# Depthwise convolution of a Conformer branch: 4 taps x 32 channels per matmul against 8 taps x 16 channels for two time phases

## The edit

A matmul of the convolution now holds 8 shifts of 16 channels in its rows and gives 16 channels of even and of odd tokens in its 32 output columns; it runs over 256 columns (one of each token pair), and 4 of them add up the taps. The number of matmuls stays 256 for each block. The gated input `U` is written with even and odd tokens apart; a shifted copy is then 16 partitions with one run of 2172 elements, 64 copies for each block in place of 32 (in block 0, 40 by GpSimd and 24 by ScalarE, all behind the last gating). The output has channels and time phases mixed over the partitions, so ScalarE evicts in halves with two biases, SiLU writes to `BAM`, and 16 DMA copies turn it back to `BA` ahead of the `co` products.

```diff
             def conv(b):
-                    if f % 4 == 0:
+                    if f == 0:
                         if b == 0:
-                            pe.wait_ge(ur0_here[f // 4], 256)
+                            pe.wait_ge(ur0_here, 640)
+                            pe.wait_ge(ur1_here, 384)
                         else:
-                            pe.wait_ge(ur_here[f // 4], 256 * b)
+                            pe.wait_ge(ur_here, 1024 * b)
                     bk = take(key)
-                    for kq in range(8):
-                        for g in range(4):
-                            ins = pe.matmul(bk[32 * g:32 * g + 32, :], lhsT=W[:, (f % 2) * 32 + g * 8 + kq, :],
-                                            rhs=UR[f // 4][:, f % 4, g, 4 * kq:4 * kq + 512], start=kq == 0, stop=kq == 7)
+                    for gg in range(2):
+                        for kq in range(4):
+                            for q in range(4):
+                                g = 2 * q + gg
+                                ins = pe.matmul(bk[32 * q:32 * q + 32, 256 * gg:256 * gg + 256], lhsT=W[:, (f % 2) * 32 + g * 4 + kq, :],
+                                                rhs=UR[:, f, g, 4 * kq:4 * kq + 256], start=kq == 0, stop=kq == 3)
...
+        def ur_rows(i):
+            g, j = i // 8, i % 8
+            n, lo = 11264 + 2176 * g, 2176 * (j % 2) + j // 2
+            return RX[16 * j:16 * j + 16, n:n + 2172], UM[16 * g:16 * g + 16, lo:lo + 2172]
...
-                act.activation(out=Y32[:, f, :], in_=bank(key)[:], func=AF.Identity, bias=pc("cdb", f)).then_inc(c_y, 1)
+                for gg in range(2):
+                    hs = slice(256 * gg, 256 * gg + 256)
+                    ins = act.activation(out=Y32[:, f, hs], in_=bank(key)[:, hs], func=AF.Identity, bias=pc("cdb", 2 * f + gg))
+                ins.then_inc(c_y, 1)
...
+            act.wait_ge(*P.freed(("cv", 0, 7)))
+            for i in range(40, 64):
+                act.dma_start(out=ur_rows(i)[0], in_=ur_rows(i)[1]).then_inc(ur1_here, 16)
...
             for half in range(2):
                 for tt in range(2 * half, 2 * half + 2):
...
                     h_store(0, tt)
-                if half == 0:
-                    pool.wait_ge(*cast_done(6))
-                pool.wait_ge(*P.freed(("cv", 0, 3 + 4 * half)))
-                for k in range(16):
-                    g, tap = k // 4, k % 4
-                    pool.dma_start(out=UR[half][32 * tap:32 * tap + 32, :, g, :],
-                                   in_=U[32 * g:32 * g + 32, 4 * half:4 * half + 4, tap:tap + 540]).then_inc(ur0_here[half], 16)
+            pool.wait_ge(halo_u, 1)
+            pool.wait_ge(cw_made, 4)
+            pool.wait_ge(*cast_done(6))
+            pool.wait_ge(*P.freed(("cv", 0, 7)))
+            for i in range(40):
+                pool.dma_start(out=ur_rows(i)[0], in_=ur_rows(i)[1]).then_inc(ur0_here, 16)
...
+            def conv_turn(b, i):
+                if i == 0:
+                    sp.wait_ge(c_silu, 8 * (b + 1))
+                q, gg, ph = i // 4, i // 2 % 2, i % 2
+                r0, r1 = 32 * q + 16 * gg, 32 * q + 16 * ph
+                sp.dma_start(out=BAF[r0:r0 + 16, 2048 * ph:2048 * ph + 2048],
+                             in_=XFS[r1:r1 + 16, 2048 + 2048 * gg:4096 + 2048 * gg]).then_inc(ba_here, 16)
...
-                if name[0] in ("ug", "uv") and name[1] >= 3 and b + 1 < nblk:
-                    k = 2 * (name[1] - 3) + (name[0] == "uv")
-                    for i in range(2 * k, 2 * k + 2):
+                if name[0] in ("ug", "uv") and name[1] >= 2 and b + 1 < nblk:
+                    k = 2 * (name[1] - 2) + (name[0] == "uv")
+                    for i in range(64 * k // 18, 64 * (k + 1) // 18):
                         shift_copy(b + 1, i)
```

More of the change, by code:

```diff
@@ L100, in _pcol @@
     PCOLS[name] = (sum(v[1] for v in PCOLS.values()), n)
-for _n, _w in [("bg", 16), ("cdw", 256), ("cdb", 8), ("clg", 8), ("clb", 8), ("bco", 8), ("gng", 16),
+for _n, _w in [("bg", 16), ("cdb", 16), ("clg", 16), ("clb", 16), ("bco", 8), ("gng", 16),
                ("fdw", 44 * 3), ("fdb", 44), ("zs", 8), ("epsx", 8), ("invf", 1), ("eps", 1), ("halfpi", 1)]:
@@ L110, in _vec, with _mixed, _conv_taps, _ident @@
     return np.ascontiguousarray(np.asarray(v, np.float32).reshape(-1, 128).T)
+def _mixed(v):
+    a = np.asarray(v, np.float32).reshape(8, 4, 2, 16).transpose(1, 3, 0, 2)
+    return np.stack([a, a], axis=1).reshape(128, 16)
+def _conv_taps(cw):
+    z = np.zeros((1, 1024), np.float32)
+    w = np.concatenate([z, cw, z])
+    j = np.arange(8)[:, None, None]
+    g = np.arange(4)[None, :, None]
+    p = np.arange(2)[None, None, :]
+    a = w[8 * g + j - p + 1].reshape(8, 4, 2, 8, 8, 16)
+    return np.ascontiguousarray(a.transpose(0, 5, 3, 4, 1, 2).reshape(128, 512))
+def _ident():
+    e = np.eye(128, dtype=np.float32)
+    ph = (np.arange(128) // 16) % 2
+    m = (ph[:, None] == ph[None, :]).astype(np.float32) / 1024
+    return np.ascontiguousarray(np.concatenate([e, m], axis=1))
 def _consts():
@@ L145, in _pack_params @@
     put("bg", _vec(np.asarray(inp["b_gate"][0]).reshape(-1)))
[L146 to L151, removed]
+    put("cdb", _mixed(inp["conv_dw_b"][0]))
+    put("clg", _mixed(inp["conv_ln_g"][0]))
+    put("clb", _mixed(inp["conv_ln_b"][0]))
     put("bco", _vec(inp["b_conv_o"][0]))
@@ L235, in build_nc @@
         MK = sb("MK", [128, H, 256], F32)
-        IDB = sb("IDB", [128, 128], BF16)
-        ID4 = sb("ID4", [128, 32], BF16)
-        ONB = sb("ONB", [128, 128], BF16)
+        IDT = sb("IDT", [128, 256], BF16)
+        ID16 = sb("ID16", [128, 16], BF16)
         NEGH = sb("NEGH", [128, 2], F32)
@@ L260, in build_nc @@
         PS = [ps("PS%d" % i, [128, 512], F32) for i in range(8)]
[L262 to L265, removed]
+        IDB, ONB = IDT[:, 0:128], IDT[:, 128:256]
+        RET, XFS = RX[:, 0:23296], RX[:, 23296:33536]
+        SBF = XFS[:, 0:2048].rearrange("p (s d e) -> p s d e", s=2, d=2)
+        XB = XFS[:, 2048:6144].rearrange("p (t c) -> p t c", t=4)
+        BAM = XFS[:, 2048:6144].rearrange("p (g f t) -> p f g t", g=2, f=8)
+        FC = XFS[:, 6144:10240].bitcast(F32).rearrange("p (s t) -> p s t", s=4)
+        BAF = BA[:].rearrange("p f t -> p (f t)")
+        BAV = BAF.rearrange("p (s f t) -> p f s t", s=2, f=8)
+        U = UM[:].rearrange("p (s f i) -> p f s i", s=2, f=8)
+        UA = UM[:].rearrange("p (a i) -> p a i", a=16)
         MIX = UM[:, 0:4096].rearrange("p (f t) -> p f t", f=8)
@@ L304, in build_nc @@
         CWB = FRB.rearrange("p (n c) -> p n c", c=32)
+        CWS = FRB.rearrange("p (n c) -> p n c", c=16)
+        MEAN, RSTD = ST[:, 0, 0:256], ST[:, 1, 0:256]
         ZH = ZHT[:, :].rearrange("p (c t) -> p c t", c=44)
@@ L357, in build_nc @@
         cg_made, halo_u = sem("cg_tanh"), sem("halo_u")
-        ur0_here = [sem("ur0_here%d" % i) for i in range(2)]
-        ur_here = [sem("ur_here%d" % i) for i in range(2)]
+        ur0_here, ur1_here, ur_here, ba_here = sem("ur0_here"), sem("ur1_here"), sem("ur_here"), sem("conv_out_turned")
         ys_made, qs_made = sem("conv_y_sum"), sem("conv_square_sum")
@@ L545, in conv_stats @@
                         bk = take(key)
-                        pe.matmul(bk[:], lhsT=ONB[:], rhs=X, start=True, stop=True).then_inc(P.full_sem(key), 1)
+                        for gg in range(2):
+                            ins = pe.matmul(bk[:, 0:256], lhsT=ONB, rhs=X[:, 256 * gg:256 * gg + 256], start=gg == 0, stop=gg == 1)
+                        ins.then_inc(P.full_sem(key), 1)
                     return
@@ L553, in conv_stats @@
                     for f in range(8):
-                        ins = pe.matmul(bk[:], lhsT=ONB[:], rhs=X[:, f, :], start=f == 0, stop=f == 7)
+                        for gg in range(2):
+                            ins = pe.matmul(bk[:, 0:256], lhsT=ONB, rhs=X[:, f, 256 * gg:256 * gg + 256], start=f + gg == 0, stop=f + gg == 8)
                     ins.then_inc(P.full_sem(key), 1)
@@ L857, in conv_out @@
                         act.wait_ge(h_gone[tt], 16)
-                act.activation(out=SQS[b == 0][:, f, :], in_=bank(key)[:], func=AF.Square, bias=pc("cdb", f)).then_inc(P.free_sem(key), 1)
+                for gg in range(2):
+                    hs = slice(256 * gg, 256 * gg + 256)
+                    ins = act.activation(out=SQS[b == 0][:, f, hs], in_=bank(key)[:, hs], func=AF.Square, bias=pc("cdb", 2 * f + gg))
+                ins.then_inc(P.free_sem(key), 1)
             def conv_mean(b):
@@ L872, in conv_silu @@
                     act.wait_ge(c_norm, 8 * b + f + 1)
-                    act.activation(out=BA[:, f, :], in_=Y32[:, f, :], func=AF.Silu, bias=pc("clb", f), scale=pc("clg", f)).then_inc(c_silu, 1)
+                    for gg in range(2):
+                        n = 2 * f + gg
+                        ins = act.activation(out=BAM[:, f, gg, :], in_=Y32[:, f, 256 * gg:256 * gg + 256], func=AF.Silu,
```

(38 more changed lines are left out.)

84 lines of the change are left out of this document (47 added, 37 removed).

## The program it belongs to

```python
u = cv * jax.nn.sigmoid(cg)                       # [16, 2048, 1024]
u = causal_depthwise_conv(u, conv_dw_w, conv_dw_b)  # 31 taps, each channel by itself
u = jax.nn.silu(layer_norm(u, conv_ln_g, conv_ln_b))
y_conv = u @ w_conv_o + b_conv_o
q, k, v = ...                                     # rotary, chunkwise retention -> y_ret
mix = sigmoid(ga + b0) * y_conv + sigmoid(gb + b1) * y_ret
h = layer_norm(ALPHA * h + mix @ w_out, ln1_g, ln1_b)
a = causal_depthwise_conv(h @ w_ffn_up, ffn_dw_w, ffn_dw_b)   # 3 taps
f = (silu(a_gate) * a_val) @ w_ffn_down
e = (p @ w_ple) * sigmoid(h @ w_ple_gate + b_ple_gate)
h = layer_norm(ALPHA * h + f + e, ln2_g, ln2_b)
```

## Baseline

| what | value |
|---|---|
| time before, median of 3 runs | 3157.26 us (3153.23 to 3158.05) |
| the profiled execution's own time | 3163.09 us |
| its span, slowest core (core 0) | 3161.5 us |
| TensorE matmuls busy | 2942.9 us, 93% of the span |
| VectorE / ScalarE / GpSimd busy | 61% / 43% / 40% |
| convolution's matmuls (L535) on the chain that ended last | 3% of the span |
| DMA, mean rate | 212 GB/s; 99984 of 270621 packets under 512 B |
| one shift copy issued by SyncE, median | 0.60 us, x224, 135 KB each |
| last convolution's PE time, both halves | about 14 us, 256 matmuls |
| DMA from 40 to 135 us of the span | mean 313 GB/s |

### Profiler output for the unedited kernel

One profiled execution on the slowest core, in us unless ns is written; L12 is line 12 of the kernel. 1 busy time (PEld: TensorE's weight loads), 2 busy tenths in 40 slices (PEclk: granted clock), 3 DMA queues, 4 the chain that ended last, 5 costly groups with the idle time before them and its releaser, 6 DMA issues.

```text
span 3161.5 us, 51362 instructions; the slowest of 8 cores (3141.0 to 3161.5 us)
## 1 busy us (share of the span) xinstructions
PE 2942.9 (93%) x15435; PEld 1362.1 (43%) x15710; DVE 1931.8 (61%) x3113; ACT 1352.4 (43%) x2045; POOL 1274.7 (40%) x1354
## 2 busy tenths in 40 slices
PE   4598777899999999999999999999999999999988
PEld 2244332344444444444444444444444444444433
DVE  4354655653777557764677637765576646774486
ACT  3585246543353425434263424534253433634151
POOL 6134113164343533365243633454332743434142
PEclk9799899999999999999999999999999999999989
DMA  8798898856665769577675767657694766656543
GB/s 274 275 331 295 312 295 301 288 185 207 184 180 174 222 199 208 178 216 193 202 208 158 217 215 198 185 177 198 208 218 165 217 209 183 188 181 166 193 125 139
DMA packets 270621, 669.29 MB, mean 212 GB/s; under 512 B 99984, under 2 KB 130704, under 8 KB 258192
## 3 DMA queue, kind: packets, MB, share of 16 engines
q1 hardware_dynamic: 232368, 535.16, 57.9%
q0 software_dynamic: 24304, 81.01, 7.9%
q10 hardware_dynamic: 13680, 49.81, 4.0%
HBM read 528.29 MB, written 85.46 MB: 194 GB/s over the span
## 4 chain that ended last, share of the span: by engine, by line
PE 75%; DMA 9%; DVE 4%; POOL 4%; issue 3%; ACT 3%; SPq 0%; ACTq 0%; DVEq 0%; POOLq 0%
PE PS L471 35%; PE PS L569 11%; PE PS L778 8%; PE PS L697 6%; DMA Y<-weights 3%; PE PS L712 3%; PE PS L738 3%; PE PS L535 3%; POOL T L1548 2%; DMA RET<-weights 1%; ACT WR L811 1%; PE PS L622 1%; DMA SF<-weights 1%; PE PS L603 1%; PE PS L618 1%
## 5 line engine op out<-in xcount | busy, mean ns | idle before, releaser
L471 PE MATMUL PS<-BA,WR 128*128 128x512 bf16 x3256 | 738.4, 383 | 48.5 <-DVE FR L1118 34.3
L471 PE MATMUL PS<-BB,WR 128*128 128x512 bf16 x3012 | 688.7, 381 | 25.3 <-ACT BB L831 8.4
L1118 DVE SCALAR_TENSOR_TENSOR FR<-PS,PAR,FR 128x511 f32<-128x511 f32 x704 | 508.0, 746 | 74.5 <-ACT ZHT L1072 35.8
L471 PEld LDWEIGHTS PS<-BA,WR 128*128 128x128 bf16 x3328 | 327.2, 99 | 449.4 <-issue 68.2
L471 PEld LDWEIGHTS PS<-BB,WR 128*128 128x128 bf16 x3072 | 299.3, 98 | 377.6 <-issue 30.2
L569 PE MATMUL PS<-WR,BB 128*128 128x512 bf16 x1997 | 448.3, 381 | 7.9 <-DVE XFS L1115 2.7
L1548 POOL TENSOR_TENSOR RET<-FR 128x512 bf16<-128x512 f32 x176 | 224.3, 1274 | 500.0 <-ACT FR L1059 500.0
L1069 ACT ACTIVATE FR<-PS,PAR 128x512 f32<-128x512 f32 x352 | 272.9, 779 | 243.3 <-PE PS L471 214.4
L1548 POOL TENSOR_TENSOR RET<-XFS 128x512 bf16<-128x512 f32 x128 | 160.2, 1272 | 436.7 <-DVE XFS L1115 435.4
L569 PEld LDWEIGHTS PS<-WR,BB 128*128 128x128 bf16 x2048 | 200.4, 98 | 249.6 <-issue 13.9
L778 PE MATMUL PS<-WR,RET 128*128 128x512 bf16 x1290 | 288.0, 382 | 10.7 <-ACT WR L811 8.5
(11 more groups left out here) (154 smaller groups left out, 3620.8 us busy)
## 6 DMA issues: line engine op xcount, KB each, us to landing
WR<-weights_bf SPq DMA_DIRECT2D x651, 512.0 KB, 4.8
weights_bf<-WR ACTq DMA_DIRECT2D x95, 512.0 KB, 10.5
Y<-weights SPq DMA_DIRECT2D x32, 1024.0 KB, 10.5
RET<-weights SPq DMA_DIRECT2D x29, 1024.0 KB, 12.1
h_kept<-T POOLq DMA_DIRECT2D x32, 512.0 KB, 3.7
T<-h_kept SPq DMA_DIRECT2D x32, 512.0 KB, 7.7
GV<-rowvecs POOLq DMA_DIRECT2D x31, 512.0 KB, 6.8
RET<-UM SPq DMA_DIRECT2D x112, 135.0 KB, 6.8
```

The source lines that it names most:

```text
L471: ins = pe.matmul(out, lhsT=W[:, kt, cols], rhs=X[:, kt, :], start=kt == 0, stop=kt == 7)
L1118: return dve.scalar_tensor_tensor(out=out, in0=in0, scalar=scalar, in1=in1, op0=op0, op1=op1)
```

## Expected

The prediction took TensorE to bound the kernel, with 93% of the span. From 3157 us it took 7 us for blocks 1 to 7 and 9 us for block 0, giving 3141 us, range 3118 to 3164.

## Timing with the edit

New time over old: 1.011, so slower.

The kernel after takes 1.011 times the time of the kernel before, 95% interval [1.009, 1.013]: its runs took 3188.28, 3189.15 and 3195.68 us, beside 3153.23 to 3158.05 us.

The account below looks back on a forecast made before the run.

Parts of the forecast that it names:

- the mechanism: Blocks 1 to 7: statistics wait for GpSimd's additions, started by ScalarE's evictions, so a 7 us shorter convolution wins almost nothing.
- the 7 us of gain: Blocks 1 to 7: 1 us counted for each of seven blocks, with only 1.6 us winnable ahead of the statistics.
- the half microsecond that the prediction allowed: Blocks 1 to 7: ScalarE's four half evictions in place of two whole ones push GpSimd's chain later by perhaps this much.
- the step that failed: Block 0: copies landed near 98 us, convolution over by 107 instead of 125 us; 9 of these 18 us survive.
- The other side: SyncE and GpSimd: 48 more copies delay weight loads, sums stretch 2 us in seven blocks, block 0 gives nothing: 3171 us; slower 0.16.
- the prediction's own sentence on the 67 us: Block 0: the new copies all wait for the last gating, near 67 us; 40 issues of 0.55 us end near 89 us.

## Looking back

### Why the prediction was wrong

**The measured outcome and its main cause.** The kernel became 1.1% slower, and the main cause lies in block 0, before the steady part begins. There each shifted copy of the new layout is one long run over all eight tiles, so that every copy waits for the last gating, and the convolution for all copies. With this order alone put into the old kernel, old copies and old matmuls kept, the work behind block 0's convolution (its first product behind the statistics) began 22.1 us later and the kernel took 1.008 times its time [1.0056, 1.0104]; in the changed kernel these figures are 24.5 us and 1.011 [1.009, 1.013]. With the start of the early copies given back to the new kernel (each copy cut in two by tiles), its ratio fell from 1.011 to 1.005 [1.0029, 1.0072].

**Steady blocks: the mechanism was right, the 7 us of gain were not there.** The prediction said that a convolution shorter by 7 us wins almost nothing in blocks 1 to 7, since the statistics behind it need GpSimd's chain of additions (it counted 16; the trace has 14) and that chain is started by ScalarE's evictions, which wait for GpSimd's last hidden product. The trace of after shows it: 28 ns for a matmul in place of 55 ns, the first eviction again 5.9 us after the convolution's start, and then a new wait of 2.9 us for GpSimd ahead of the statistics. I had put it at 1 us won for each block. In the last block, on core 0, the statistics did come 0.9 us earlier behind the convolution's start, but the prediction had no term for what the new wait does to the clock: behind it the granted clock was 0.68, and the products up to the end of that stage took 6.4 us in place of 4.75 us. From block 2 to block 7 the kernels differ by 0.5 us (medians), so the term of 7 us was zero.

**Half evictions: right in kind.** ScalarE's four half evictions took 1.43 us for a tile, where two whole ones took 1.14 us, and GpSimd's chain started 2.44 us behind the first of them in place of 1.99 us, near the half microsecond that the prediction allowed. The Trainium skill, "ScalarE: Activation LUTs", section "What ACT_TABLE_LOAD costs", gives an activation with a pointer bias about 280 ns plus 0.833 ns for each element of a row, with 93 ns of overlap; an estimate by it is 2 x 614 ns = 1.23 us for two whole and 4 x 400 ns = 1.6 us for four half ones. The trace agrees that splitting adds a fixed part each time; its own durations are shorter (0.36 us from start to start for a half one, 0.57 us for a whole one), and they decide.

**Block 0: the step that failed.** The prediction said that the new copies, issued up to 89 us, would land near 98 us because their packets are "four times as long and four times fewer among the weight loads", and counted 9 us won. On core 0 they landed at 126.6 us (the old ones at 116.4 us), and from there to the statistics it was 16.5 us in place of 11.8 us. Three things were wrong in that one step:

- The packets were long already. In block 0 GpSimd issues, and its queue carried 1024 packets of 4320 bytes, 246 ns each; the changed kernel has 1024 of 4344 bytes at 262 to 303 ns. Only SyncE's queue, in the steady blocks, had packets of 1080 bytes. I had taken the packets from the source's runs, and not from the queue's records.
- That the new copies start only behind the last gating was in the prediction (67 us), but its price was not. Half of the old copies used the DMA engines between 61 and 84 us; in their place the engines moved nothing for 5 us, and then all copies stood beside some 7 MB of weight loads and stores issued at the same gating. With SyncE's loads and stores held back until the copies were there, the same copies landed at 99.9 us and not at 126.6 us; with the old copies merely issued late, the landing moved from 110.2 to 125.2 us (medians). So it is the traffic beside the copies, not their shape, that made the landing late.
- The overlap was forgotten: the old kernel convolved and evicted four tiles while the other half's copies were on their way. With both halves waited for at once, and nothing else changed, the old kernel began the work behind the convolution 7.1 us later; of the whole time 0.2% was seen, which is not clear of no change (1.002 [1.0, 1.004]).

The Trainium skill, "DMA: Bandwidth & Descriptors", section "Queues, rings and completion order", says that each DMA engine goes round between the queues that have work for it, packet by packet. The runs fit this as far as they go: with loads in SyncE's queue the copies of GpSimd's and ScalarE's queues had all landed 38 us after the last issue, and without them within 3 us. Which queue got which share of an engine was not measured.

**The other side.** The way to a slower kernel that I had named was SyncE's longer list of work in the steady blocks and stretched sums of GpSimd, at 3171 us. The steady blocks show nothing of it: the last block's chain of sums took 17.3 us, before 17.4 us, and from block 2 to block 7 the time is the same. The kernel went slower by another way, which the prediction's own sentence on the 67 us contained.

**What stays open.** Of the 38 us on the median core, 22 us are shown by the late order in the old kernel. Another 2.4 us lie ahead of the work behind the convolution (24.5 - 22.1 us), and they are the statistics themselves: these start at 143.1 us in both kernels, but take 5.3 us in the new one and 3.2 us in the old one with the late order (core 0). The granted clock there was 0.69 against 1.00, behind a wait of 8.0 us for ScalarE's evictions against 2.1 us.

The other 14 us, 9 in the rest of block 0 and 4 in block 1, are not settled. They are mostly idle time of TensorE: 70.0 us in the rest of block 0 (from the first product behind its statistics to the convolution of block 1) and 26.1 us in block 1, against 63.5 and 17.6 us in the old kernel with the late order, whose idle time there is that of the old kernel (63.0 and 17.1 us). So the late order alone doesn't cause them. Both kernels load and cast their weights there with DMA engines about 90% busy (0.92 before, 0.90 after), and a disturbed order of loads is possible, but it was only argued. The table of staging places, which was changed in its last four entries, can't be the cause in block 0: these four loads are issued from 603 us on. ScalarE's issuing of copies is not it either: with all copies issued by GpSimd the rest of block 0 took 389.5 us, and with ScalarE issuing its 24 of them (and evicting whole banks) 390.4 us on the same chip.

### What to carry to other kernels

A layout that makes copies longer also makes them depend on more producers; price the lost early start and the lost overlap at the one place where nothing hides a copy, here the first block, before the gain in packets. Take the packet sizes from the records of the queue that issues the copies, since two queues can cut the same runs differently. And before counting a faster stage, follow the wait that ends last behind it: here a chain on GpSimd, started by something else, took 6 of the 7 us, and the lower clock behind the new wait took the rest.

### What the runs showed of the hardware

- GpSimd's queue moved the 32 old copies of block 0, each with 32 partitions of four runs of 1080 bytes, as 1024 packets of 4320 bytes, 246 ns each; SyncE's queue moved the same pattern as packets of 1080 bytes, 86 ns each.
- To issue a copy cost nearly the same for both patterns (core 3): GpSimd 0.484 us for 16 runs and 0.550 us for 128; SyncE 0.574 us and 0.60 us (the latter on core 0). Twice as many copies thus cost almost twice the issue time.
- Four-way column tiles of 128x32 weights kept their pace at half the columns: 28 ns for a matmul of 256 columns with its weight load, 55 ns for one of 512.
- 24 issues by ScalarE took 17.8 us beside the weight loads and 31.2 us without them (15.6 to 17.8 and 29.9 to 31.2 us over the eight cores); the cause was not looked for.
- Behind a wait of TensorE of 2.9 us the granted clock was 0.68 over the next stretch (2796 to 2800 us), where it had been 1.00, and eight matmuls of 512 columns took 2.73 us in place of 1.89 us. On core 0 this was so in five of six blocks, so that a stall of TensorE cost more than its own length.
